# Mixing by three fp32r products from a W_out split on chip, with the entry affine moved into PSUM and a new order of the projections of chunk 1

## The chip, the cores and the metric

The kernel runs on one core of one Trainium2 chip. The metric is the device time of one execution in microseconds (us), lower is better. The core has TensorE (PE, with its weight loads as PEld), VectorE (DVE), ScalarE (ACT), GpSimd (POOL) and the queue engine SyncE (SP), which here only issues DMAs. ACT and POOL issue some DMAs too.

## The reference, cut to what matters

One decoder layer over 2048 tokens of width 1024, in float32: an entry LayerNorm, a combined projection, three causal mixers, the output projection W_out with a residual and a LayerNorm, a router, and a mixture of 32 experts with a last LayerNorm.

```python
h = layer_norm(x, ln_in_g, ln_in_b)
z = h @ w_in                                   # 1024 -> 2176 columns
a_gate_b, a_gate_c, a_val, b_val, b_gate, p_in = jnp.split(z, cuts, axis=-1)
y_a = a_gate_b * causal_depthwise_conv(a_gate_c * a_val, conv_a_w)            # 3 taps
v = causal_depthwise_conv(b_val * jax.nn.sigmoid(b_gate), conv_b_w) + conv_b_b  # 31 taps
y_b = jax.nn.silu(layer_norm(v, ln_conv_g, ln_conv_b))
y_c = multiscale_pool(p_in, pool_w, pool_scale)
mix = jnp.concatenate([y_a, y_b, y_c], axis=-1) @ w_out
h = layer_norm(DEEPNORM_ALPHA * h + mix, ln_mix_g, ln_mix_b)
expert_idx, gates = shared_router(h, router_w, router_b)
f = grouped_moe(h, expert_idx, gates, w_gate, w_up, w_down)
h = layer_norm(DEEPNORM_ALPHA * h + f, ln_ffn_g, ln_ffn_b)
```

## The kernel before, in words

The order of every engine's work is written out by hand; engines meet at semaphores alone, and each engine runs its list in order.

**Mixer.** The 2048 tokens go in four chunks of 512, numbered 0 to 3. For a chunk, `x_transposes` (L506) turns the normalised tokens so that the model width lies on partitions; ACT copies each of the eight transposed slices to `hT_hi` (rounded to fp32r) and DVE subtracts to get the rest, `hT_lo` (`hT_high` L777, `hT_low` L1012). `projection` then makes 17 tiles of z, each by 8 x 3 = 24 fp32r products of 128x128 by 512 columns (L525 to L527: high by high, high by low, low by high). The split weights `wsp` sit in a ring of 3 slots: in chunk 0 they are made on chip (ACT rounds, L748; POOL subtracts, L1399) and stored to DRAM; chunks 1 to 3 read them back, 1 MB for each tile (`load_split`, L400).

DVE does the long convolution, 31 taps of 3 instructions (L1026, L1029, L1033), with its sums in PSUM. The mean and variance over channels of its result are products with a matrix of ones on PE (L534, L540); DVE computes the inverse root on the full 128x512 tile by 11 instructions (`rsqrt`, L339 to L344), and normalises and gates (`conv_b_norm`). `conv_a` (L1045 to L1051) is the 3-tap convolution. In an iteration c of the main loop (1 to 3), PE does the 17 tiles of chunk c, with the mean and variance of chunk c-1 between them (`MEAN_AT`, `VAR_AT`) and, from c = 2, the routing transposes and logits (L583, L592) of chunk c-2; then it does the mixing of chunk c-1: `mix_half` (L561) is 8 fp32 products `yT` by `wout` for each of 4 token tiles and 2 column halves, 64 products for a chunk. `wout` is one resident 4 MB tile that SP loads after chunk 0. Between the halves PE transposes the slices of chunk c+1. DVE takes each half with the residual (`mix_take`, L1107), makes its statistics for each token tile (`mix_stats`), ACT normalises (`norm_mix`), POOL applies gain and offset (`affine_mix`, L1393, L1395). The entry LayerNorm's gain is DVE's (`gain_in`, L1008) and its offset POOL's (`affine_in`, L1388); the transposes wait for both.

**Tail of the mixer.** After the mixing of chunk 2 nothing is left for PE but the mean, the variance and the routing of chunk 2, and then the mixing and the routing of chunk 3. DVE's routing arithmetic for the first 12 token tiles lies between its takes of chunk 3. POOL writes 32 list entries by indirect DMAs (L1441), in four groups; the last two groups need the logits of chunk 3. Then it loads all lists (`idx_all`, L1485), gathers the first block's tokens (`xg`, L1465), and the experts begin.

**Experts.** For each expert six 1 MB pieces of weights are loaded, rounded by ACT (L898) and subtracted by DVE (L1282), and multiplied by three fp32r products (L665 to L667, L702 to L707). The pieces of expert 0 are loaded as soon as chunk 3's projections are done, and are split by DVE while POOL writes the last lists.

Of the kernel before, what the change touches and what calls it, by code (L numbers as in the profile page):

```python
# [41 lines left out]
RING = 3  # L42
RAW = 4
TAPS_FIRST = (4, 16)
TAPS_EARLY = (0, 3, 10, 20)
TAPS_MIX = (None, (4, 5, 7, 8, 10, 11, 12, 13), (10, 11, 12, 14, 15, 16, 17, 18), (21, 23, 25, 27, 29, 31, 31, 31))
# [4 lines left out]
NORM_AT = (None, 9, 6)  # L51
# [26 lines left out]
NPAR = RW0 + KD * E  # L78
# [51 lines left out]
Z_B = [("b", t, second, 2 * t + second) for t in range(TA) for second in range(2)]  # L130
Z_POOL = [("pool", t, 0, 2 * TA + t) for t in range(TP)]
Z_A = [("a", t, second, 2 * TA + TP + 2 * t + second) for t in range(TA) for second in range(2)]
Z_GATE = [("gate", t, 0, 4 * TA + TP + t) for t in range(TA)]
Z_FIRST = Z_B + Z_POOL + Z_A + Z_GATE
Z_NEXT = Z_POOL + Z_B + Z_GATE + Z_A


def z_tile(c, m):
    return (Z_FIRST if c == 0 else Z_NEXT)[m]


def pair_number(c, kind, t):
    return t + (0 if kind == "b" else TA)


def after_z(c, kind, t, second=0):
    return c * NZ + [z[:3] for z in (Z_FIRST if c == 0 else Z_NEXT)].index((kind, t, second)) + 1

# [5 lines left out]
def program(nc, x, w_in, w_out, w_gate, w_up, w_down, pool_w, params, rows, router_b, con, entry, pads, out):  # L154
# [29 lines left out]
    wout = ma("wout", [P, KD, D])  # L184
# [16 lines left out]
    bst = ma("bst", [P, 24])  # L201
# [5 lines left out]
    mixer.close()  # L207

# [70 lines left out]
        "conv_b_done", "conv_a_done", "pool_d_done", "mean_ready", "centred", "squares", "var_ready",  # L279
# [8 lines left out]
        "idx_ld", "xg_ld", "y_st",  # L288
# [5 lines left out]
    ] + [f"{n}{s}" for n in ("win_ld", "split_st") for s in range(RING)] + [f"raw_ld{r}" for r in range(RAW)] + [  # L294
# [42 lines left out]
    def rsqrt(chain, y, v, t, eps_of, eps=EPS):  # L337
# [3 lines left out]
        for _ in range(3):  # L341
            chain.step(V.scalar_tensor_tensor(t, y, -0.5, y, ALU.mult, ALU.mult))
            chain.step(V.tensor_tensor(t, t, v, ALU.mult))
            chain.step(V.scalar_tensor_tensor(y, t, 1.5, y, ALU.add, ALU.mult))  # L344
# [4 lines left out]
    X_BANKS = ((2, 3, 4, 5, 6, 7), (3, 4, 2), (0, 1), (0, 1))  # L349
# [10 lines left out]
    def pool_bank(c, t):  # L360
        return 2 if t == 0 else ((c + 1) * NZ + 1) % 2
# [7 lines left out]
    with nc.Block() as block:  # L369
# [3 lines left out]
        def _(sp):  # L373
# [19 lines left out]
            def load_split(c, m):  # L393
                g, tile = c * NZ + m, z_tile(c, m)[3]
                s, t = g % RING, tile % RING
                sp.wait_ge(S["z_ready"], g - RING + 1)
                if c == 1:
                    sp.wait_ge(S[f"split_st{s}"], 16 * len(range(s, NZ, RING)))
                    sp.wait_ge(S[f"split_st{t}"], 16 * (tile // RING + 1))
# [23 lines left out]
            sp.wait_ge(S["set_up"], 2)  # L423
# [15 lines left out]
            for m in range(NZ):  # L439
                load_split(1, m)  # L440
                if m == RING:
                    load_x(2)
                if 6 <= m < 6 + TPC:
                    load_res(0, m - 6)
                if m >= NZ - PADD // 2:
                    for i in range(2):
                        n = 2 * (m - (NZ - PADD // 2)) + i
                        sp.dma_start(list_dram.rearrange("(p i n) c -> i p n c", p=P, i=PADD)[n], pad[:]).then_inc(S["list_pad_st"], 16)
            for c in range(2, NC):
                for m in range(NZ):  # L450
                    load_split(c, m)
                    if m == RING - 1 and c + 1 < NC:
                        load_x(c + 1)
                    if m >= 5 and (m - 5) % 2 == 0 and (m - 5) // 2 < TPC:
                        load_res(c - 1, (m - 5) // 2)
# [1097 lines left out]
```

## Time and profile before

| | us |
|---|---|
| median of 3 runs (1743.01 to 1743.68) | 1743.04 |
| the profiled execution | 1744.92 |
| its span, first to last instruction | 1743.1 |

| stage, us from the span's start | length |
|---|---|
| entry | 0 to 32.5 |
| chunk 0: projections, transposes of chunk 1 | 32.5 to 139.4 |
| chunk 1: projections; mixing of chunk 0 | 139.4 to 239.7; to 298.2 |
| chunk 2: projections; mixing of chunk 1 | 298.2 to 408.6; to 467.0 |
| chunk 3: projections; mixing of chunk 2 | 467.0 to 577.4; to 632.3 |
| tail of the mixer; mixing and routing of chunk 3 | 632.3 to 752.0 |
| lists, first gather | 752.0 to 803.7 |
| experts; last LayerNorm | 803.7 to 1690; to 1743.1 |

A stage's bound is the engine that is busy all through it; a wait is read from the chain of work that ended last and from the timeline of the engine that waited. The records of neighbouring matmuls overlap, so a product's cost is the distance between two starts and not the duration of a record. One fp32 product leaves two records.

### The profile page before, as it was taken

How to read it: one execution, taken by the hardware profiler on the slowest of the kernel's cores; microseconds unless marked ns; L12 is line 12 of the kernel's file. 1: busy time of each engine (PE TensorE's matmuls, PEld its weight loads, DVE VectorE, ACT ScalarE, POOL GpSimd, SP SyncE). 2: the span in 40 equal slices, each digit the busy share in tenths (PEclk: the TensorE clock that was granted, in tenths of full speed). 3: DMA queues.
4: the chain of work that ended last, by engine and by line, in shares of the span. 5: the costliest groups of instructions: out<-in, count | busy, mean ns of one | idle time of the engine just before them, and what ended most of it. 6: DMA issues, size and time to landing. Idle time of an engine off the chain costs nothing.

```text
span 1743.1 us, 22596 instructions
## 1 busy us (share of the span) xinstructions
PE 1547.7 (89%) x6600; PEld 1172.5 (67%) x6601; DVE 1239.8 (71%) x1838; ACT 762.5 (44%) x832; POOL 658.3 (38%) x439
## 2 busy tenths in 40 slices
PE   3998999999999997825999999998999999998920
PEld 3777765885588553424878778777878878777820
DVE  4799587998768987563559566588354486588858
ACT  3321211221221021133668666687355577687823
POOL 3560312131210131464446344363234355463415
PEclk9999999999999998857999999999999999999965
DMA  7977551753076321118779957799656687799964
GB/s 275 380 283 304 209 182 49 262 196 145 25 253 206 145 96 50 49 50 263 254 265 363 334 193 246 250 371 378 199 193 204 205 294 267 265 367 378 352 244 181
DMA packets 132522, 401.87 MB, mean 231 GB/s; under 512 B 9584, under 2 KB 11120, under 8 KB 123632
## 3 DMA queue, kind: packets, MB, share of 16 engines
q1 hardware_dynamic: 110544, 324.20, 50.2%
q0 software_dynamic: 14992, 51.45, 11.9%
q10 hardware_dynamic: 6944, 25.69, 3.7%
q8 instruction: 22, 0.36, 0.1%
q14 instruction: 20, 0.16, 0.0%
HBM read 323.13 MB, written 78.71 MB: 231 GB/s over the span
## 4 chain that ended last, share of the span: by engine, by line
PE 71%; DVE 11%; DMA 10%; issue 3%; POOL 2%; ACT 2%; ACTq 0%; DVEq 0%; SPq 0%; POOLq 0%
PE bank L561 12%; PE bank L667 7%; PE bank L665 7%; PE bank L666 7%; PE bank L525 6%; PE bank L527 6%; PE bank L526 6%; PE bank L702 4%; PE bank L703 4%; PE bank L707 4%; DMA piece<-in_w_down 3%; DMA piece<-in_w_gate 3%; DVE w_lo L1282 2%; PE bank L592 2%; PE bank L689 1%
## 5 line engine op out<-in xcount | busy, mean ns | idle before, releaser
L1282 DVE TENSOR_TENSOR w_lo<-piece,w_hi 128x2048 fp32r<-128x2048 f32 x192 | 426.0, 2286 | 1.5 <-ACT w_hi L898 1.0
L898 ACT ACTIVATE w_hi<-piece 128x2048 fp32r<-128x2048 f32 x192 | 361.8, 1911 | 26.9 <-DMA piece<-in_w_down 17.1
L665 PE MATMUL bank<-w_hi,xT_hi 128*128 128x512 f32 x736 | 287.3, 390 | 2.0 <-DVE xT_lo L1286 2.0
L667 PE MATMUL bank<-w_hi,xT_lo 128*128 128x512 f32 x736 | 287.4, 391 | 0.0
L666 PE MATMUL bank<-w_lo,xT_hi 128*128 128x512 f32 x736 | 287.1, 390 | 0.0
L561 PE MATMUL bank<-wout,yT 128*128 128x512 f32 x512 | 229.2, 607 | 3.8 <-DVE res L1107 3.8
L1029 DVE SCALAR_TENSOR_TENSOR bank<-vbuf,par,bank 128x512 f32<-128x512 f32 x348 | 231.6, 750 | 0.1
L525 PE MATMUL bank<-hT_hi,wsp 128*128 128x512 f32 x544 | 217.6, 400 | 5.2 <-DMA wsp<-w_in_split 3.8
L527 PE MATMUL bank<-hT_hi,wsp 128*128 128x512 f32 x544 | 213.0, 392 | 0.0
L526 PE MATMUL bank<-hT_lo,wsp 128*128 128x512 f32 x544 | 212.9, 391 | 0.0
L561 PEld LDWEIGHTS bank<-wout,yT 128*128 128x128 f32 x512 | 99.0, 195 | 124.6 <-issue 119.1
L1469 POOL DMA_INDIRECT row_sums<-ysb,idx_s x49 | 131.5, 2685 | 86.1 <-ACT ysb L911 75.8
L1293 DVE TENSOR_TENSOR hh<-bank,sig 128x512 f32<-128x512 f32 x46 | 31.7, 689 | 181.3 <-ACT sig L917 181.3
L702 PE MATMUL bank<-w_hi,hhT_hi 128*128 128x512 f32 x368 | 148.8, 404 | 13.3 <-ACT hhT_hi L926 13.2
L665 PEld LDWEIGHTS bank<-w_hi,xT_hi 128*128 128x128 f32 x736 | 138.6, 188 | 31.1 <-issue 2.4
L666 PEld LDWEIGHTS bank<-w_lo,xT_hi 128*128 128x128 f32 x736 | 138.6, 188 | 28.7
L667 PEld LDWEIGHTS bank<-w_hi,xT_lo 128*128 128x128 f32 x736 | 138.5, 188 | 28.8
L703 PE MATMUL bank<-w_lo,hhT_hi 128*128 128x512 f32 x368 | 145.4, 395 | 0.0
L1463 POOL COPY idx_g<-idx_all 128x4 int32 x46 | 8.6, 186 | 327.8 <-PE bank L661 324.4
L525 PEld LDWEIGHTS bank<-hT_hi,wsp 128*128 128x128 f32 x544 | 102.8, 189 | 28.5 <-DMA wsp<-w_in_split 4.0
L526 PEld LDWEIGHTS bank<-hT_lo,wsp 128*128 128x128 f32 x544 | 102.8, 189 | 22.7 <-issue 1.9
L527 PEld LDWEIGHTS bank<-hT_hi,wsp 128*128 128x128 f32 x544 | 102.7, 189 | 21.8
(186 smaller groups left out, 2168.9 us busy)
## 6 DMA issues: line engine op xcount, KB each, us to landing
piece<-in_w_gate SPq DMA_DIRECT2D x64, 1024.0 KB, 8.2
piece<-in_w_up SPq DMA_DIRECT2D x64, 1024.0 KB, 11.3
piece<-in_w_down SPq DMA_DIRECT2D x64, 1024.0 KB, 13.2
wsp<-w_in_split SPq DMA_DIRECT2D x51, 1024.0 KB, 5.6
w_in_split<-wsp SPq DMA_DIRECT2D x17, 1024.0 KB, 5.5
res<-in_w_in SPq DMA_DIRECT2D x17, 512.0 KB, 8.3
xin<-in_x SPq DMA_DIRECT2D x16, 512.0 KB, 6.3
h_scratch<-xin ACTq DMA_DIRECT2D x16, 512.0 KB, 7.0
```

The costliest lines, as they stand in the source:

```text
L525: T.matmul(bank, hi[:, k, :], hT_hi[:, k, :], start=(k == 0), stop=False)
L526: T.matmul(bank, hi[:, k, :], hT_lo[:, k, :], start=False, stop=False)
L527: last = T.matmul(bank, lo[:, k, :], hT_hi[:, k, :], start=False, stop=(k == KD - 1))
L561: last = T.matmul(bank[:], yT[:, k, i * P:(i + 1) * P], wout[:, k, half * 512:(half + 1) * 512], start=(k == 0), stop=(k == KD - 1))
L665: T.matmul(bank, lhs_hi, rhs_hi, start=start, stop=False)
L666: T.matmul(bank, lhs_hi, rhs_lo, start=False, stop=False)
L667: return T.matmul(bank, lhs_lo, rhs_hi, start=False, stop=stop)
L702: T.matmul(bank, hhT_hi[:, k, :], w_hi[p][:, k % 2, cols], start=(k == 0), stop=False)
L703: T.matmul(bank, hhT_hi[:, k, :], w_lo[p][:, k % 2, cols], start=False, stop=False)
L898: A.activation(w_hi[p][:], piece[p][:], ACT.Copy).then_inc(S["w_hi_done"], 1)
L1029: ch.open(V.scalar_tensor_tensor(acc, src, w, acc, ALU.mult, ALU.add))
L1282: V.tensor_tensor(w_lo[p][:], piece[p][:], w_hi[p][:].bitcast(F32), ALU.subtract).then_inc(S["w_lo_done"], 1)
```

## The change

- **Mixing.** `wout` goes. W_out comes in 8 tiles of 512 KB (two 128-row blocks by 512 columns), through the same ring of split weights as the projections (now 5 slots; the room of `wout` pays for it and for `yhi`). ACT rounds a tile (`mix_high`), POOL subtracts (`mix_low`). `yT` is split too: `y_high` on ACT, `y_low` on POOL. PE does three fp32r products where one fp32 product was: `mix_tile` (chunks 0 and 1, a weight tile over all four token tiles, the four sums open in four banks) and `mix_rows` (chunks 2 and 3, row by row; the 8 tiles stay on chip, 5 in the ring and 3 in room that the projections no longer need, so these 3 are loaded once chunk 3's projections are done). The pieces of expert 0 overlap the ring in SBUF and are loaded when the mixing of chunk 3 is done.
- **Entry affine.** `gain_in` goes. PE transposes the tokens as soon as ACT has normalised them; ACT applies gain and offset to the transposed slice in PSUM (`hT_high`: two activations in a row for each slice). POOL does gain and offset for the residual copy. From chunk 2 on all slices pass through one bank.
- **Convolutions.** The first tap of both is ACT's (`first_tap_b`, `first_tap_a`). The inverse root of the variance is computed on 4 partitions by 128 and spread over the partitions by PE (`channel_variance`, `spread_rstd`). `mix_stats` handles four token tiles at once in chunks 0 and 1.
- **Order.** In iteration 1 (the second chunk) the z tiles come pool, a, b, gate; the positions of mean, variance and routing move, and so do the taps between the takes on DVE.
- **Lists.** In the tail, DVE splits expert 0's pieces only when all list entries have landed; POOL loads expert 0's lists first, SP the other 31 later, ahead of expert 1's pieces.

```diff
-RING = 3
+RING = 5
-MEAN_AT = (None, 7, 6, 4)
-VAR_AT = (None, 10, 8, 6)
+MEAN_AT = (None, 9, 6, 4)
+VAR_AT = (None, 11, 8, 6)
+SPREAD_AT = (None, 13, 10, 8)
+ROUTE_AT = 4
...
-    X_BANKS = ((2, 3, 4, 5, 6, 7), (3, 4, 2), (0, 1), (0, 1))
+    X_BANKS = ((2, 3, 4, 5, 6, 7), (3, 4, 2), (2,), (2,))
...
-            sp.dma_start(wout[:], w_out.rearrange("(k p) n -> p k n", p=P)).then_inc(S["wout_ld"], 16)
...
             sp.wait_ge(S["z_ready"], NC * NZ)
+            for r in range(RING, NM):
+                sp.dma_start(raw_weights(NC - 2, r), w_out[r].rearrange("p (k n) -> p k n", k=KD)).then_inc(S[f"wmix_ld{r - RING}"], 16)
+            for i in range(TPC):
+                load_res(NC - 1, i)
+            sp.wait_ge(S["mix_ready"], NC * TPC * 2)
             for p in range(PIECES):
                 load_piece(0, p)
-            for i in range(TPC):
-                load_res(NC - 1, i)
             sp.wait_ge(S["xg_ld"], 16)
+            lists = list_dram.rearrange("(p e b) c -> p e b c", p=P, e=E)
+            sp.dma_start(idx_all[:, 1:, :, :], lists[:, 1:, :, :]).then_inc(S["idx_rest"], 16)
...
+            def mix_tile(c, r):
+                g = ring_at(c + 1, NZ + r)
+                half, q = r // 4, r % 4
+                pe.wait_ge(S["mw_low"], c * NM + r + 1)
+                pe.wait_ge(S["y_low"], c * KD + 2 * (q + 1))
...
+                    for n, k in enumerate(PAIRS[q]):
+                        cols = slice(n * CHUNK, (n + 1) * CHUNK)
+                        y_hi, y_lo = yhi[:, k, i * P:(i + 1) * P], yT_lo[:, k, i * P:(i + 1) * P]
+                        T.matmul(bank, y_hi, hi[:, cols], start=(q == 0 and n == 0), stop=False)
+                        T.matmul(bank, y_hi, lo[:, cols], start=False, stop=False)
+                        last = T.matmul(bank, y_lo, hi[:, cols], start=False, stop=(q == 3 and n == 1))
...
+            def spread_rstd(c):
+                pe.wait_ge(S["b_rstd"], c + 1)
+                for i in range(TPC):
+                    last = T.matmul(psum[VAR][:, i * P:(i + 1) * P], con_s[0:TPC, ID0 + i:ID0 + i + 1].to_broadcast([TPC, P]), rs[0:TPC, 0, 0:P],
+                                    start=True, stop=True)
...
             def hT_high(c, j):
+                bank = psum[x_bank(c, j)][:]
                 act.wait_ge(S["x_turned"], c * KD + j + 1)
-                A.activation(hT_hi[:, j, :], psum[x_bank(c, j)][:], ACT.Copy).then_inc(S["hT_high"], 1)
+                if c > 0:
+                    A.activation(bank, bank, ACT.Identity, bias=par_col(BI0 + j), scale=par_col(GI0 + j)).then_inc(S["x_scaled"], 1)
+                    act.wait_ge(S["x_scaled"], (c - 1) * KD + j + 1)
+                A.activation(hT_hi[:, j, :], bank, ACT.Copy).then_inc(S["hT_high"], 1)
...
             dve.sem_inc(S["hh_ready"], CREDIT["hh_ready"])
+            dve.wait_ge(S["list_st"], 16 * 2 * NT)
             for p in range(PIECES):
                 split_low(0, p)
-            dve.wait_ge(S["list_st"], 16 * 2 * NT)
...
+                    pool.wait_ge(S["x_turned"], (c + 1) * KD)
+                    Q.tensor_tensor(xin[:, i, :], xin[:, i, :], rowp[:, 0, :], ALU.mult).then_inc(S["scaled1"], 1)
...
+            def mix_low(c, r):
+                w = mix_weights(c - 1, r)
+                pool.wait_ge(S["mw_high"], (c - 1) * NM + r + 1)
+                Q.tensor_tensor(w[:, 1], raw_weights(c - 1, r), w[:, 0].bitcast(F32), ALU.subtract).then_inc(S["mw_low"], 1)
```

## Rows read from the trace of the kernel before

**Rows 1.** The page: the chain that ended last, its shares of the span by engine
```profile
PE 71%; DVE 11%; DMA 10%; issue 3%; POOL 2%; ACT 2%; ACTq 0%; DVEq 0%; SPq 0%; POOLq 0%
```
**Rows 2.** Busy us by stage: PE, PEld, DVE, ACT, POOL; clock, DMA share, GB/s
```profile
298.20:408.60 110.40, 110.40 (x521) 90.12 (x521) 105.84 (x172) 25.29 (x41) 25.31 (x13) 1.00 0.61 210
577.40:632.30 54.90, 54.90 (x129) 24.32 (x129) 47.24 (x106) 4.32 (x4) 16.00 (x7) 1.00 0.31 115
665.10:752.00 86.90, 77.61 (x219) 40.40 (x218) 45.50 (x156) 11.88 (x18) 34.95 (x25) 0.85 0.12 46
```
**Rows 3.** The chain in order of time: mixing of chunk 2, logits of a tile
```profile
330.80 1.71 PE bank L592 x16
577.40 54.93 PE bank L561 x128
```
**Rows 4.** The chain in the experts: token slices as stationary operand, four fp32r products
```profile
823.44 0.91 PE bank L707 x4
```
**Rows 5.** Timeline of ACT: evacuations of the first two z tiles of chunk 1
```profile
147.49 0.60 ACT L740 ACTIVATE pbuf<-bank 128x512 f32<-128x512 f32 x1 [11.21 <-PE bank L527]
152.93 0.60 ACT L740 ACTIVATE pbuf<-bank 128x512 f32<-128x512 f32 x1 [4.84 <-PE bank L527]
```
**Rows 6.** The chain: POOL's part of a split weight tile; the loads for chunk 1
```profile
107.68 2.37 POOL wsp L1399
117.03 22.34 DMA wsp<-w_in_split
```
**Rows 7.** Timeline at the start of chunk 1: ACT, then PE
```profile
130.44 1.56 ACT L777 ACTIVATE hT_hi<-bank 128x512 fp32r<-128x512 f32 x3
...
139.42 0.79 PE L525 MATMUL bank<-hT_hi,wsp 128*128 128x512 f32 x1 [3.77 <-DMA wsp<-w_in_split]
```
**Rows 8.** Groups of instructions, 300 to 469 us, DVE and POOL: busy us, mean ns
```profile
L1029 DVE SCALAR_TENSOR_TENSOR bank<-vbuf,par,bank 128x512 f32<-128x512 f32 x102 | 67.9, 749 | 0.0
L1008 DVE TENSOR_TENSOR xin<-xin,rowp 128x1024 f32<-128x1024 f32 x4 | 9.0, 2300 | 0.0
L343 DVE TENSOR_TENSOR nwt<-nwt,nwv 128x1 f32<-128x1 f32 (+1 forms) x15 | 2.4, 160 | 0.5
L1388 POOL TENSOR_TENSOR xin<-xin,rowp 128x1024 f32<-128x1024 f32 x4 | 12.5, 3148 | 3.0 <-DVE xin L1008 3.0
L1393 POOL TENSOR_TENSOR res<-res,rowp 128x1024 f32<-128x1024 f32 x4 | 9.5, 2370 | 47.6 <-ACT res L785 47.6
```
**Rows 9.** Timeline of DVE: conv_a of chunk 0, conv_a and inverse root of chunk 3
```profile
191.15 4.06 DVE L1048 SCALAR_TENSOR_TENSOR yT<-ubuf,par,yT 128x512 f32<-128x512 f32 x6
...
639.64 8.26 DVE L1048 SCALAR_TENSOR_TENSOR yT<-ubuf,par,yT 128x512 f32<-128x512 f32 x6
...
649.75 0.68 DVE L339 TENSOR_SCALAR rs<-bank 128x512 f32<-128x512 f32 x1
...
657.51 1.89 DVE L1095 TENSOR_TENSOR cb<-cb,rs 128x512 f32<-128x512 f32 x3
```
**Rows 10.** Timeline of PE: the last mixing of chunk 3
```profile
720.35 15.68 PE L561 MATMUL bank<-wout,yT 128*128 128x512 f32 x32
```
**Rows 11.** Timeline of POOL: the last list entries, then the load of the lists
```profile
773.45 0.97 POOL L1441 DMA_INDIRECT token_lists<-entry_s,slot_i  x1 [0.30 <-issue]
774.72 2.16 POOL L1441 DMA_INDIRECT token_lists<-entry_s,slot_i  x1 [0.31 <-issue]
...
781.59 1.90 POOL L1441 DMA_INDIRECT token_lists<-entry_s,slot_i  x1 [0.30 <-issue]
785.35 0.58 POOL L1485 DMA_DIRECT2D idx_all<-token_lists  x1 [1.86 <-DMA token_lists<-entry_s,slot_i]
```
**Rows 12.** Timeline of DVE: splitting expert 0's pieces, and its first tokens
```profile
773.75 13.30 DVE L1282 TENSOR_TENSOR w_lo<-piece,w_hi 128x2048 fp32r<-128x2048 f32 x6 [0.19 <-DVE blocks_i L1274]
801.56 1.36 DVE L1286 TENSOR_TENSOR xT_lo<-bank,xT_hi 128x512 fp32r<-128x512 f32 x2 [14.51 <-ACT xT_hi L902]
```
**Rows 13.** The chain: expert 1's first pieces, issued when the first tokens have landed
```profile
800.68 14.90 DMA piece<-in_w_gate
```

More of the change, by code:

```diff
@@ L538, in channel_variance @@
                 pe.wait_ge(S["squares"], (c + 1) * TA)
-                for t in range(TA):
-                    last = T.matmul(psum[VAR][:], onesd[:], sq[:, t, :], start=(t == 0), stop=(t == TA - 1))
+                for i in range(TPC):
+                    for t in range(TA):
+                        last = T.matmul(psum[VAR][0:TPC, 0:P], sel[:, TPC - 1 - i:2 * TPC - 1 - i], sq[:, t, i * P:(i + 1) * P],
+                                        start=(i == 0 and t == 0), stop=(i == TPC - 1 and t == TA - 1))
@@ L553, in mix_half @@
-            def mix_half(c, i, half):
-                if i == 0 and half == 0:
-                    pe.wait_ge(S["conv_a_done"], (c + 1) * TA)
-                    pe.wait_ge(S["y_done"], (c + 1) * TA)
-                    pe.wait_ge(S["yc_done"], (c + 1) * TP)
-                wait(pe, "mix_taken", (c * TPC + i - 1) * 2 + half + 1)
-                bank = psum[MIX + half]
-                for k in range(KD):
-                    last = T.matmul(bank[:], yT[:, k, i * P:(i + 1) * P], wout[:, k, half * 512:(half + 1) * 512],
-                                    start=(k == 0), stop=(k == KD - 1))
+                T.matmul(psum[pool_bank(c, t)][:], pw[:, t, :], dp[:, t, :], start=True, stop=True).then_inc(S["pool_y_ready"], 1)
@@ L814, in _ @@
                 norm_first(i)
-            for m in range(RING):
+            for m in range(AHEAD):
                 split_win(m)
@@ L1146, in _ @@
-                conv_b(c, range(done))
-                pool_windows(c)
-                for i in range(TPC):
-                    if i == TPC - 1 and c + 1 < NC:
-                        hT_low(c + 1, 6)
-                        hT_low(c + 1, 7)
-                    for half in range(2):
-                        conv_b(c, range(done, taps[2 * i + half]))
-                        done = taps[2 * i + half]
-                        mix_take(c - 1, i, half)
-                    mix_stats(c - 1, i)
-                    if i < TPC - 1 and c + 1 < NC:
-                        hT_low(c + 1, 2 * i)
-                        hT_low(c + 1, 2 * i + 1)
+                if c > 1:
+                    conv_a(c - 1)
@@ L1407, in _ @@
                 affine_in(0, i)
-            for m in range(RING):
+            for m in range(AHEAD):
                 split_win(m)
@@ L1452, in _ @@
             list_entries(1, 1)
-            for i in range(TPC):
-                pool.wait_ge(S[f"h2_st{i}"], 32 * NC)
-            pool.wait_ge(S["list_st"], 16 * 2 * NT)
             def gather(j, source):
```

654 lines of the change are left out of this document (469 added, 185 removed).

## The prediction

> **What bounds the kernel now.** The shares of the chain of waits come first: PE carries most of it [rows 1]. Then busy time by stage, since an average mixes stages. From chunk 2's projections to the end of its mixing PE is busy all the time and at full clock, while DVE reaches 105.8 of 110.4 us in a projection stage and 47.2 of 54.9 in a mixing stage, and ACT and POOL stay far below [rows 2]. So in the chunks PE sets the time with DVE close behind, and an edit there is worth what it takes from PE. The tail is of another kind: in the 86.9 us of chunk 3's mixing and routing PE works 77.6 us at a mean clock of 0.85 and DVE 45.5 [rows 2]; each waits for the other in turn. Before the experts PE does nothing, and POOL's lists, a gather and DVE set the time [rows 11, 12]. The experts themselves (886 us) are not touched but for their start.
>
> **The price of a product.** A chunk's mixing is 64 fp32 products in 54.93 us, 0.858 each [rows 3]. A z tile is 24 fp32r products, and tile follows tile after 5.44 us [rows 5], 0.227 each, the change of bank included. With token slices as stationary and weights as moving operand, as the new mixing has them, four take 0.91 [rows 4], the same. Three of them replace one fp32 product: 0.68 for 0.858. The new mixing has 192 per chunk, 8 x 5.44 = 43.5 us, so **11.4 us less for each chunk** in which PE is the bound. The Trainium skill (Floating Point Precision) says that true fp32 takes four passes through the array. By that count three products for one save a quarter, 13.7 of 54.9; the rows give 11.4, as 0.227 is a little over a quarter of 0.858, and the sum uses the rows.
>
> **Chunks 0 to 2, PE.**
> - Mixing: 3 x 11.4 = -34.2.
> - The variance keeps 12 products of a quarter of the columns each, in place of three; logits show that 16 records of even 32 columns take 1.71 us, 0.107 per record [rows 3]. 24 records of 128 columns are then some 2.6 us, about what the full variance costs now. The spreading is new: 4 products, 8 records, 0.86 us. Three times: +2.6.
> - Transposes and pool maps are the same work, only at other places; one of the two maps of chunk 3 now lies within the mixing of chunk 2: +0.9.
> - From chunk 2 on the slices of the entry go through one bank: transpose, ACT, ACT, DVE, and only then the next. Each needs some 3 us plus up to two taps of DVE (six instructions at 67.9 / 102 = 0.67 us, 4 us [rows 8]), and has a mixing tile of 5.44 us beside it. The last slices are closer (2.7 us); I take 0.5 us of stall for each of two chunks, bounds 0 and 5: +1.0.
>
> **The start of chunk 1.** Now three things stand there: the loads, 4 MB of W_out ahead of the split tiles (22.3 us in the chain [rows 6]); the transposes; and a wait of 3.77 us for the load, after which the first tile is evacuated at 147.49 rather than some 5.5 us after 139.42 [rows 5, 7]: PE comes out of the pause at the lower of its two levels for 11 products. The change takes W_out out of the queue, so the wait goes. What is late next is ACT: ahead of its first slice (130.44 now [rows 7]) it gets three first taps of conv_a and two more copies of the pool maps, about 2.5 us, and each slice needs two activations in a row, 1.3 to 1.4 us instead of 0.5. Eight slices end at about 143.5, the first tile at 144.5: -2.8 (bounds -5 and +3; with such gaps the clock may stay low for some tiles). Behind this, DVE starts conv_a of chunk 0 and has 21 taps left (it had 15), 42 us, before the mean, which PE asks for after tile 9, 49 us after tile 0. With 6 us for conv_a that fits by 1 us; with POOL's new affine beside it (next part) it is 4 us late. I take +2, bounds 0 and 8. Together -0.8.
>
> **What POOL, ACT and DVE get.** POOL gets, for chunk 2 as an example: 4 gains (4 x 2.37 [rows 8]), 8 weight splits of 2.37 [rows 6], 8 splits of y at half of that. With the 25.3 and 16.0 us that it has now in such stages [rows 2] this is some 79 us of the 158 that the chunk then takes: it hides, as the splits of a weight tile have 5.44 us each. ACT gets some 24 us to the 25.3 and 4.3 that it has [rows 2]. DVE loses the gain (9.0 us [rows 8]), most of the inverse root (7.8 us from 649.75 to 657.51 [rows 9], against 11 instructions of about 0.2 on a small tile [rows 8]), the first taps, and the small steps of three of four `mix_stats` (13 each at about 0.2 us [rows 8], 8 us): some 150 us [rows 2] fall to 125. So DVE stays under PE. Each weight tile of the chunks 2 and 3 that stays on chip costs nothing after its split; the three loaded late (1.5 MB) have 11 us of mixing before they are needed.
>
> Where both POOL and DVE work from SBUF, they hold each other up. conv_a's six instructions took 4.06 us with POOL idle and 8.26 with POOL at work [rows 9], POOL's offset 3.15 us beside the gain against 2.37 alone [rows 8]. The Trainium skill (SBUF, section Who interferes with whom) has this as an exclusive lock, for a DVE instruction with two SBUF inputs while a GpSimd one reads SBUF. The change more than doubles POOL's work in the chunks; this is a rival below.
>
> **The tail of the mixer.** From the end of chunk 2's mixing (632.3) to that of chunk 3 (720.35 + 15.68 = 736.0 [rows 10]) it is 103.7 us now. After: the inverse root gives 5.6, the first tap about 1, but the spreading is queued on PE behind the routing of tile 2, the sigmoid still stands before the routing of tile 3 on ACT, and y must be split (3 ACT copies, 3 POOL subtractions). I follow the lists of the engines and get a start of the mixing 29.6 us after 632.3 instead of 32.8. Then 8 x 5.44 = 43.5; 3.5 more in the first half tile, which runs at the low clock and waits for y's low part; 2 x 4 for the routing of two tiles that now lies between (1.7 of logits [rows 3], transposes, hand-offs to ACT); 1.3 for the prefix sums. With three banks in turn PE need not wait for DVE's takes, whose 45.5 us [rows 2] lie beside it. Sum 85.9: **-17.8** (bounds -8, if DVE's steps of routing still hold PE up as now, and -24). The last tile's affine on POOL is now queued behind 12 list entries: +1.8 (0 to 4).
>
> **Lists and the first expert.** DVE no longer splits pieces while POOL writes lists. Four entries follow each other after 2.3 us instead of 1.27 (774.72 to 781.59 against 773.45 to 774.72 [rows 11]) and the last is longer by 0.9: -3.9. Then DVE's splitting, hidden now, is in the open: from the lists (785.35) 13.3 + 1.4 + 0.5 = 15.2 us to the first product, where it is 18.35 now (803.7), as the gather of expert 0 alone no longer waits for all lists: -3.1 (bounds -5 and +1). Expert 0's pieces are loaded after the last mixing; 6 MB need about 20 us, and 45 are left before the lists end: nothing. Expert 1's first pieces, in the chain for 14.9 us [rows 13], are queued behind 1 MB of lists: +2 (0 to 5).
>
> **Sum.** -34.2 + 2.6 + 0.9 + 1.0 - 0.8 - 17.8 + 1.8 - 7.0 + 2.0 = -51.5. The profiled execution took 1744.9, its span is 1743.1, and the median of the runs 1743.0, so the sum is set against 1743.0: **1691.5 us**.
>
> **Rivals.**
> 1. *POOL and DVE block each other.* For: [rows 9] shows 4.2 us lost on six instructions, and the chunks keep about 15 DVE instructions with two SBUF inputs outside the taps beside twice the POOL work. Against: the taps, most of DVE's work, read their sum from PSUM and keep a mean distance of 0.67 us through stages in which POOL works too [rows 8]. Price: 4 to 6 us before each of three means, as the slack there is 1, 4 and 3 us, and 8 in the tail: +20, 1711. By the page's rule of a full block, this is what would happen. Chance 0.22.
> 2. *The tail gives more.* PE and DVE fit together better and the clock stays up: another -12 there, 1680. Chance 0.13.
> 3. *The tail gives nothing but the products.* The chain of y on DVE, ACT and PE stays as long as it is, and half of the last 11.4 is lost to waits: -6 instead of -17.8, with some stalls in the chunks, 1703 to 1725. Chance 0.11 beyond rival 1.
> 4. *Slower: W_out's tiles are not ready.* A streamed tile can be loaded only when its slot's product is done; load (about 5 us), ACT 1.1 and POOL 2.4 make some 8.5 us. If POOL comes to it late, because its list of affine steps is in order ahead of the splits, PE waits for each of 16 streamed tiles. From 3.2 us per tile the whole gain is gone; fully exposed it is 16 x 8.5 = 136, 1828. Against: five slots let four loads run ahead, and POOL is busy for half the time. Chance 0.03.
> 5. *It does nothing*, as DVE and not PE sets the chunks: within 0.2%, 0.02. Against: PE has no idle time there at all [rows 2].
>
> **How the numbers follow.** The forecast as summed, 1684 to 1702, has 0.49. Its own costs reach from -24 to +8 in the tail and the stalls; with rival 1 and part of 2 and 3 the range is 1679 to 1716, which leaves out about 2 in 10. About 0.2% (3.5 us) can be told from no change. Faster by more: 0.95; within: 0.02; slower: 0.03.
>
> **What would show it.** The mixing tile of 24 products at 5.44 us, in three chunks PE busy without a gap; the chunk 2 period (start of projections to the end of mixing) at about 158 us; the first evacuation of chunk 1 at 144 to 145; the last mixing's end 86 us after that of chunk 2; list entries at 1.27; the first expert's product 15 us after the last list landed. It is wrong if PE waits for `mw_low`, for the mean, or at the start of chunks 2 and 3, or if the clock is below 1 in the chunks.

## The result, and the profile after

The changed kernel takes 1753.75 us (median of 4 runs, 1753.09 to 1754.42), the kernel before in the same comparison 1743.19: ratio 1.0063, interval 1.0048 to 1.0078. It is **10.6 us slower**, where 51.5 us less were forecast. The profiled execution has a span of 1751.3 us against 1743.1. Everything below is measured on such spans.

The page of the changed kernel: busy time by engine, and the shares of the chain that ended last.

```profile
PE 1523.9 (87%) x6960; PEld 1231.8 (70%) x6961; DVE 1220.7 (70%) x1696; ACT 837.0 (48%) x936; POOL 793.9 (45%) x507
...
PE 55%; DVE 25%; DMA 8%; issue 5%; POOL 3%; ACT 3%; ACTq 0%; DVEq 0%; POOLq 0%; SPq 0%
```

The chain is the first thing to read. In [rows 1] PE held 71% of it and DVE 11%; now it is 55% and 25%. The experts are the same work in both, so these shares have moved ahead of them. Busy time by stage of the changed kernel (us of the stage, then PE, PEld, DVE, ACT, POOL; clock, DMA share, GB/s); the stages are chunk 1's projections, mixing of chunk 0, chunk 2's projections, mixing 1, chunk 3's projections, mixing 2, and from there to the end of mixing 3:

```profile
137.50:250.70 113.20, 103.67 (x449) 82.49 (x448) 92.77 (x132) 26.39 (x39) 40.89 (x22) 0.94 0.50 186
250.70:301.10 50.40, 50.24 (x229) 39.65 (x227) 43.51 (x67) 20.68 (x29) 21.74 (x14) 1.00 0.44 147
301.10:415.90 114.80, 111.10 (x543) 91.23 (x544) 90.61 (x150) 36.88 (x57) 62.97 (x31) 1.00 0.63 229
415.90:474.30 58.40, 51.59 (x230) 40.77 (x228) 50.01 (x66) 19.01 (x26) 20.20 (x11) 0.94 0.30 109
474.30:591.60 117.30, 112.54 (x542) 91.80 (x543) 86.67 (x137) 32.58 (x53) 62.31 (x31) 0.99 0.58 206
591.60:640.70 49.10, 46.99 (x195) 37.30 (x193) 47.72 (x69) 8.16 (x8) 22.97 (x10) 0.97 0.12 43
640.70:744.60 103.90, 83.64 (x381) 65.96 (x380) 79.31 (x206) 26.19 (x43) 42.05 (x24) 0.84 0.22 82
```

The same stages of the kernel before, each measured from its first product as here (so the borders lie up to 1.2 us off those of the table of stages), took 100.2, 59.7, 109.1, 59.8, 109.0, 55.1 and 103.7 us, and PE was busy all through the first six. Of the 11.4 us that a mixing was to save, mixing 0 gives 9.3, mixing 2 gives 6.0 and mixing 1 only 1.4; the three projection stages are longer by 13.0, 5.7 and 8.3, and the tail gives nothing (+0.2). The start of chunk 1 (139.4 to 137.5) gives 1.9. What PE waited for in these 620 us (in total, times, longest):

```profile
PE bank L628 <- DVE cb L1255: 15.7, 3, 9.5
PE bank L598 <- DVE hT_lo L1231: 9.3, 6, 6.6
PE bank L628 <- DVE res L1334: 9.2, 1, 9.2
PE bank L746 <- ACT xin L1005: 9.1, 6, 3.0
PE bank L713 <- POOL wsp L1672: 2.1, 1, 2.1
```

L628 is the mean over channels, which needs conv_b complete; L598 turns the entry of the next chunk through the single bank; `res L1334` is the last take of a mixing. Three of the five name DVE, 34.2 us in all. For the tiles of W_out PE waits 2.1 us in all.

**What holds DVE up.** The timeline of DVE at conv_a of chunk 0, and at the statistics of the mixed rows at the start of chunk 2:

```profile
140.42 16.96 DVE L1265 SCALAR_TENSOR_TENSOR yT<-ubuf,par,yT 128x512 f32<-128x512 f32 x6
...
302.59 2.47 DVE L1339 BATCH_NORM_STATS2 bst<-res 128x6 f32<-128x512 f32 x4
...
305.55 2.41 DVE L379 TENSOR_SCALAR nwv<-mv 128x4 f32<-128x4 f32 x1
308.00 2.31 DVE L380 TENSOR_SCALAR rstd<-nwv 128x4 int32<-128x4 int32 x1
310.35 0.16 DVE L382 SCALAR_TENSOR_TENSOR nwt<-rstd 128x4 f32<-128x4 f32 x1
310.54 2.25 DVE L383 TENSOR_TENSOR nwt<-nwt,nwv 128x4 f32<-128x4 f32 x1
```

And POOL in the same stretch, its new entry affine:

```profile
303.05 2.40 POOL L1658 TENSOR_TENSOR xin<-xin,rowp 128x1024 f32<-128x1024 f32 x1
305.53 2.40 POOL L1660 TENSOR_TENSOR xin<-xin,rowp 128x1024 f32<-128x1024 f32 x1
307.89 2.40 POOL L1658 TENSOR_TENSOR xin<-xin,rowp 128x1024 f32<-128x1024 f32 x1
310.36 2.41 POOL L1660 TENSOR_TENSOR xin<-xin,rowp 128x1024 f32<-128x1024 f32 x1
```

Steps on so few numbers took 0.16 us each in [rows 8] (there 128 x 1), and the same twelve steps on 128 x 4 take 2.3 us together in `pool_entry_small` below, where POOL's instructions are short. Here they take 13.0, as five of them take 2.3 each. Such a step ends when a POOL instruction of 2.40 ends: 305.55 + 2.41 = 307.96 against 305.53 + 2.40 = 307.93. The operation need not be long, and not have two tensor inputs either (L379 has one): it waits until the POOL instruction ends. Not every DVE instruction does: the four `BATCH_NORM_STATS2`, which also read SBUF, lie beside POOL's instructions from 303.05 on and take 0.6 each, in `pool_entry_small` 2.46 together. At conv_a six instructions take 16.96 us instead of 4.06 [rows 9], and there POOL is slowed too (its 2.40 become 2.7 to 2.85 at 142.75 to 156.91). The taps that add into PSUM (L1251) keep a distance of 0.66 us beside such POOL work (27 of them in 17.86 us from 318.54 on). In what follows this mutual waiting is called the lock.

### The profile page after: what moved, and what is told of

The parts are those of the page before. It is cut to its first block, busy times and chain, and to the rows that moved or that the text cites. A ratio compares the mean times of both kernels' runs of the same rounds, so it can differ in the third digit from the quotient of the medians.

```text
span 1751.3 us, 23410 instructions
## 1 busy us (share of the span) xinstructions
PE 1523.9 (87%) x6960; PEld 1231.8 (70%) x6961; DVE 1220.7 (70%) x1696; ACT 837.0 (48%) x936; POOL 793.9 (45%) x507
## 4 chain that ended last, share of the span: by engine, by line
PE 55%; DVE 25%; DMA 8%; issue 5%; POOL 3%; ACT 3%; ACTq 0%; DVEq 0%; POOLq 0%; SPq 0%
DVE bank L1251 7%; PE bank L829 7%; PE bank L828 7%; PE bank L827 7%; PE bank L864 4%; PE bank L865 4%; PE bank L869 4%; PE bank L619 4%; PE bank L621 3%; PE bank L620 3%; DMA piece<-in_w_gate 3%; DVE w_lo L1552 3%; DMA piece<-in_w_down 2%; PE bank L746 1%; PE bank L676 1%
## 5 line engine op out<-in xcount | busy, mean ns | idle before, releaser
L1122 ACT ACTIVATE w_hi<-piece 128x2048 fp32r<-128x2048 f32 x192 | 362.4, 1912 | 27.5 <-DMA piece<-in_w_down 16.7
L1251 DVE SCALAR_TENSOR_TENSOR bank<-vbuf,par,bank 128x512 f32<-128x512 f32 x336 | 223.8, 750 | 0.1
L864 PE MATMUL bank<-w_hi,hhT_hi 128*128 128x512 f32 x368 | 148.7, 404 | 12.4 <-ACT hhT_hi L1150 12.3
L896 ACT ACTIVATE raw<-bank 128x512 f32<-128x512 f32 x48 | 28.6, 596 | 196.2 <-PE bank L621 180.5
L1135 ACT ACTIVATE ysb<-bank,idx_all 128x512 f32<-128x512 f32 x92 | 63.1, 685 | 101.5 <-PE bank L869 73.3
## 6 DMA issues: line engine op xcount, KB each, us to landing
piece<-in_w_up SPq DMA_DIRECT2D x64, 1024.0 KB, 11.4
```

Of the source, the lines that this page charges most:

```text
L864: T.matmul(bank, hhT_hi[:, k, :], w_hi[p][:, k % 2, cols], start=(k == 0), stop=False)
L1122: A.activation(w_hi[p][:], piece[p][:], ACT.Copy).then_inc(S["w_hi_done"], 1)
L1251: ch.open(V.scalar_tensor_tensor(acc, src, w, acc, ALU.mult, ALU.add))
```

## The experiments

All were compared with the kernel before on their own chip, where it took 1741.8 to 1744.2 us (median) with a spread of some 5 us either way; a ratio is to that. Where the runs scatter, stages of the profiled executions are compared; a stage that an edit leaves alone repeats well (mixing 0 has 50.5 us in all of these runs that keep its products).

**1. Is PE the bound?** `m_two` leaves out the third product of the mixing (low part of y with high part of W_out), in all four chunks, so its output lacks that term. The diff shows the edit for chunks 0 and 1; chunks 2 and 3 have the same one in `mix_rows`.

```diff
-                        T.matmul(bank, y_hi, lo[:, cols], start=False, stop=False)
-                        last = T.matmul(bank, y_lo, hi[:, cols], start=False, stop=(q == 3 and n == 1))
+                        last = T.matmul(bank, y_hi, lo[:, cols], start=False, stop=(q == 3 and n == 1))
```

> Leaves out the third product (low part of y by high part of W_out): 64 products less in each chunk's mixing, 14.5 us of TensorE in each of four chunks, all other work the same; the output is a little less exact. Theory 1 (after the change VectorE and not TensorE sets the time of the chunks): the four mixings together give at most 25 us of these 58, the gaps ahead of transposes, means and takes grow instead: 1729 to 1745. Theory 2 (TensorE is still the bound and its waits are separate accidents): at least 45 of 58 us, below 1709.

1741.91 us, ratio 0.9984 (0.9972 to 0.9996). 58 us of PE work bring 11.8. What PE waited for:

```profile
PE bank L598 <- DVE hT_lo L1226: 18.5, 11, 10.6
PE bank L741 <- ACT xin L1000: 16.7, 6, 10.5
PE bank L628 <- DVE res L1329: 16.2, 1, 16.2
PE bank L628 <- DVE cb L1250: 15.9, 3, 9.7
```

The same three waits for DVE have grown from 34.2 to 50.6 us, and that for ACT's copies ahead of the logits from 9.1 to 16.7. PE's products alone don't set the time of the changed kernel's mixer.

**2. Is it POOL's new work?** `pool_entry_small` cuts the entry affine of chunks 1 to 3 to one column (the residual rows then lack gain and offset). `pool_gate` changes no work: POOL only begins it later. `taps16` gives DVE six taps ahead of the start of chunk 1, when it has time.

```diff
-                    Q.tensor_tensor(xin[:, i, :], xin[:, i, :], rowp[:, 0, :], ALU.mult).then_inc(S["scaled1"], 1)
+                    w = slice(0, 1)
+                    Q.tensor_tensor(xin[:, i, w], xin[:, i, w], rowp[:, 0, w], ALU.mult).then_inc(S["scaled1"], 1)
                     pool.wait_ge(S["scaled1"], (c - 1) * TPC + i + 1)
-                Q.tensor_tensor(xin[:, i, :], xin[:, i, :], rowp[:, 1, :], ALU.add).then_inc(S["h_ready"], 1)
+                w = slice(0, D if c == 0 else 1)
+                Q.tensor_tensor(xin[:, i, w], xin[:, i, w], rowp[:, 1, w], ALU.add).then_inc(S["h_ready"], 1)
```

```diff
             for c in range(1, NC):
+                if c == 1:
+                    pool.wait_ge(S["conv_a_done"], TA)
+                else:
+                    pool.wait_ge(S["mix_stat"], c - 1)
                 for i in range(TPC):
                     affine_in(c, i)
```

```diff
-TAPS_FIRST = (4, 10)
+TAPS_FIRST = (4, 16)
```

> POOL's gain and offset of the entry for chunks 1 to 3 work on one column instead of 1024 (left out: the affine of the residual copy, so the residual is off by the gain of 1 +- 0.02). 24 instructions of 2.4 us go from POOL, VectorE's work is the same. Theory 1 with POOL as the cause: the small steps of the statistics at the start of chunks 2 and 3 fall from 2.3 us to 0.2, conv_a of chunk 0 from 17 us to 4, the wait of 9.5 us ahead of the first mean goes; 15 to 30 us less than 1753.75. Rival (VectorE is late because of the order of its own list, POOL does not matter): within 4 us of 1753.75.

> No work changes: POOL only starts the entry affine of chunk 1 when conv_a of chunk 0 is done, and that of chunks 2 and 3 when the statistics of the rows are done. Theory 1 with POOL as the cause: VectorE gets back 13 us in chunk 1 and 10 to 12 us at the start of chunks 2 and 3, POOL loses 5 to 8 us in each and has room for it: 12 to 28 us less than 1753.75. Rival: POOL now is later and nothing is gained, 1753 to 1762.

> Six taps of the long convolution (18 instructions, 12 us of VectorE) go back from behind the transposes of chunk 1 to ahead of them, where VectorE stood idle. If the wait of 9.5 us ahead of the first mean is VectorE's lateness in chunk 1, it goes, and with it the slow clock behind it: 9 to 14 us less than 1753.75, if nothing later takes it back. If it is POOL's lateness (halo, products) that comes next, less than 4 us.

`pool_entry_small` gives 1763.22 us, ratio 1.0117 (1.0094 to 1.0139), which says nothing by itself: with other residual rows the tokens fill 48 expert blocks instead of 46. Up to the experts it can be read: the first expert's product starts at 789.60 instead of 812.73, **23.1 us sooner**, for work that isn't PE's.

`pool_gate` gives 1740.38 us, ratio 0.9985 (0.9976 to 0.9995), 13.4 less than the changed kernel and in the lower part of the 12 to 28 expected. The timeline of DVE at the start of chunk 1:

```profile
140.44 4.06 DVE L1265 SCALAR_TENSOR_TENSOR yT<-ubuf,par,yT 128x512 f32<-128x512 f32 x6
144.42 1.89 DVE L1269 TENSOR_TENSOR yT<-yT,gb 128x512 f32<-128x512 f32 x3
146.22 13.91 DVE L1251 SCALAR_TENSOR_TENSOR bank<-vbuf,par,bank 128x512 f32<-128x512 f32 x21
```

16.96 us are 4.06 again, and PE's three waits for the mean (15.7 us) are gone from the list. It has a price that shows in that list too: PE now waits 8.4 us for the rows that POOL scales ahead of the routing (`res L1667`, twice).

`taps16` gives 1744.52 us, ratio 1.0002 (0.9986 to 1.0018), -9.2: the first wait of 9.5 us goes and the other two stay (6.2 us). conv_a still takes 16.96 us in this run, so the lock costs PE only what DVE lacks of room.

**3. The second place.** In mixing 2 PE still waits 10.4 us for the last take in `pool_gate`. DVE in that stage, and POOL beside it:

```profile
582.68 2.73 DVE L1297 TENSOR_TENSOR rs<-rs 64x524 f32<-64x524 f32 x1
585.45 5.60 DVE L1284 SCALAR_TENSOR_TENSOR dp<-rs,con_s,pbuf 64x512 f32<-64x512 f32 x2
591.09 2.79 DVE L1295 TENSOR_TENSOR rs<-pbuf 128x526 f32<-128x526 f32 x1
593.91 2.78 DVE L1299 TENSOR_TENSOR rs<-rs 128x524 f32<-128x524 f32 x1
596.73 0.70 DVE L1300 TENSOR_TENSOR rs<-rs 128x520 f32<-128x520 f32 x1
```

```profile
582.04 5.65 POOL L1672 TENSOR_TENSOR wsp<-wraw,wsp 128x1024 fp32r<-128x1024 f32 x2
587.65 8.48 POOL L1672 TENSOR_TENSOR wmix<-wraw,wmix 128x1024 fp32r<-128x1024 f32 x3
```

POOL's weight splits end at 596.13, and from 596.73 on the same kind of step takes 0.70 instead of 2.8. `windows` moves these nine instructions (the sliding sums of the pool branch; 18.3 us from 581.4 on) behind four taps in chunk 2, and behind four taps and two takes in chunk 3; `gate_windows` does that on top of `pool_gate`.

```diff
-                if c > 1:
-                    pool_windows(c)
...
+                        if c > 1 and j == 1:
+                            pool_windows(c)
...
                         mix_take(c - 1, i, half)
                         half_stats(c - 1, i, half)
+                        if n == 1:
+                            pool_windows(c)
```

> The changed kernel with POOL's entry affine held back as in pool_gate, and with the sliding sums of the pool branch (nine DVE instructions from SBUF) moved in the lists of chunks 2 and 3: behind the first four taps and one or two takes of the loop instead of ahead of it, so that they come after POOL's last weight splits. In pool_gate those sums stand from 581.4 to 599.8 us in chunk 3 with steps of 2.8 us while POOL splits five weight tiles of 2.4 us each; once POOL is done the same steps take 0.70. Theory (the two engines hold each other up and DVE sets the last mixing of chunk 2, where PE then waits 10.4 us for the last take): the sums take 8 us instead of 18, PE's wait falls to under 3 us, and the first expert's product comes at about 792 instead of 800.3: total 1731 to 1733. Rival (DVE sets that stage by its own list, the lock only shifts idle time): no change within 1.5 us.

> The changed kernel with the sliding sums alone moved behind four taps (chunks 2 and 3), POOL's entry affine left where it is. In the changed kernel these sums have steps of 2.8 us beside POOL's splits (413 to 426 and 593 to 606 us) where they take 0.70 beside an idle POOL. Theory: the two places of collision are independent, so this gives by itself what it gave on top of the held-back affine: PE's wait of 9.2 us ahead of chunk 3's mean falls to under 3 us, 7 to 9 us in all, 1745 to 1747. Rival (the stall only moves): under 2 us.

`gate_windows` gives **1732.62 us, ratio 0.9944 (0.9923 to 0.9964)**: faster than both kernels, 21 us under the changed one, with not an instruction of work less, as expected (1731 to 1733). Its DVE, where these sums now take 7.5 us:

```profile
593.87 0.69 DVE L1295 TENSOR_TENSOR rs<-pbuf 128x526 f32<-128x526 f32 x1
594.59 0.70 DVE L1297 TENSOR_TENSOR rs<-rs 64x524 f32<-64x524 f32 x1
595.33 1.53 DVE L1284 SCALAR_TENSOR_TENSOR dp<-rs,con_s,pbuf 64x512 f32<-64x512 f32 x2
```

PE's wait for the last take is 3.0 us. `windows` alone gives 1749.35, ratio 1.0024 (1.0004 to 1.0044): 4.4 less than the changed kernel, where 7 to 9 were expected. In both pairs the stage from mixing 2 to chunk 3's mean shortens by the same 8.2 us (58.3 to 50.1), so in that stage the one collision doesn't depend on the other; without the gate a part of the gain is lost again elsewhere.

**4. Is PE the bound once the two are apart?** `gate_windows_two` is `gate_windows` without the third product (the diff of `m_two` added; that term is missing in its output).

> gate_windows with the third product (low part of y with the high part of W_out) left out of the mixing: 58 us less PE work over four chunks (64 of 192 products of 0.227 in each). From the changed kernel the same cut gave 11.8 us of 58, as PE then waited for DVE (18.5 us for the entry's low parts, 16.2 for the last take, 15.9 for the means). Theory: with POOL and DVE apart, PE is still not the bound in the mixings of chunks 1 and 2, because DVE has 48 to 52 us of work there without any collision; only chunk 0's and chunk 3's mixing give their 14.5 each in part: 18 to 30 us less than gate_windows, 1703 to 1715. If PE were the bound throughout (rival): 50 to 58 less, under 1683. If DVE's list sets everything: under 12 less.

1719.53 us, ratio 0.9860 (0.9838 to 0.9882): 13.1 less than `gate_windows`, of 58 us of PE work. That is below the range of the theory and just above "DVE's list sets everything". The waits:

```profile
PE bank L598 <- DVE hT_lo L1226: 17.3, 11, 8.9
PE bank L741 <- ACT xin L1000: 16.7, 6, 10.5
PE bank L628 <- DVE res L1329: 13.5, 1, 13.5
PE bank L732 <- POOL res L1664: 12.7, 4, 4.7
```

So the lock is one cause, and behind it stands another: with a product less PE waits for DVE, ACT and POOL instead. Their own lists and the hand-overs between them are nearly as long as PE's three products.

**5. DVE's idle time, and three smaller things.** `x_early` loads chunk 3's rows two tiles sooner, as DVE stands idle 12.4 us for them. `best1` puts `pool_gate`, `taps16`, `x_early`, the change of experiment 6 and a shorter queue ahead of POOL's last affine together; `best2` adds a later routing; `gate_windows_turn` is `gate_windows` with POOL's affine steps of entry and mixed rows in turns of two and the two changes of the tail.

```diff
-                    if m == 12 and c + 1 < NC:
+                    if m == 10 and c + 1 < NC:
                         load_x(c + 1)
...
-ROUTE_AT = 4
+ROUTE_AT = 6
...
-            list_entries(0, 0)
+            list_entries(0, 0, range(0, 9))
             affine_mix(NC - 1, 3)
+            list_entries(0, 0, range(9, 12))
```

> The changed kernel with the rows of chunk 3 loaded two tiles earlier in chunk 2 (after tile 10 of the load list instead of 12, some 11 us). DVE stands idle for 12.4 us at 353.8 to 366.2 for these rows. If DVE's own list sets the time of chunk 1's last part and chunk 2 (the theory), then most of these 11 us come back in the chain of chunk 1's branch b and the taps of chunk 2: 3 to 8 us less in all. If PE or the lock of POOL and DVE alone sets it (rival), DVE makes up its idle time later and nothing changes, within 1 us.

> Four edits to the changed kernel together: POOL waits for conv_a of chunk 0 ahead of the entry affine of chunk 1 and for the mixed rows' statistics ahead of that of chunks 2 and 3 (alone: -13.4 us), 16 taps ahead of the first conv_a instead of 10 (alone: -9.2), the lists of expert 0 loaded ahead of POOL's fills, the rows of chunk 3 two tiles earlier, and the last affine on POOL after 9 list entries rather than 12. The two first remove the same stall of 9.5 us before the first mean, so they don't add up: together some -15; the tail gives -2.5 and -2, the rows -2. Theory: 1732, so faster than both kernels. Rival (DVE is the bound from chunk 1 to the tail whatever is moved): not under 1738.

> As the kernel with the five edits together, with the routing of chunks 0 and 1 two tiles later in the next chunk (from tile 6 instead of 4). With POOL held back PE waits 8.4 us in two places for the rows that POOL scales ahead of the routing. Later routing covers that wait: another -4 to -8 us if PE is the bound there, nothing if DVE is.

> As gate_windows, and on POOL two entry tiles, two tiles of mixed rows, two entry tiles, two of mixed rows instead of four and four (chunks 2 and 3), the lists of expert 0 loaded ahead of POOL's fills, the last affine after 9 list entries. PE waits 8.4 us for the rows ahead of the routing in pool_gate; theory: 4 to 8 us of that go: 1726. Rival (DVE bound in chunks 2 and 3): as gate_windows.

`x_early`: 1754.75, ratio 1.0074 (1.0053 to 1.0094), no gain. DVE's idle time has only moved. In the changed kernel it has:

```profile
366.23 1.29 DVE L1209 BATCH_NORM_STATS2 bst<-xin 128x6 f32<-128x512 f32 x2 [12.38 <-DMA xin<-in_x]
...
381.34 1.89 DVE L1319 TENSOR_TENSOR cb<-cb,bank 128x512 f32<-128x512 f32 x3 [1.27 <-PE bank L642]
```

and in `x_early`:

```profile
355.30 1.29 DVE L1209 BATCH_NORM_STATS2 bst<-xin 128x6 f32<-128x512 f32 x2 [0.89 <-DMA xin<-in_x]
...
367.04 0.28 DVE L379 TENSOR_SCALAR rs<-bank 4x128 f32<-4x128 f32 x1 [3.13 <-PE bank L635]
...
381.94 1.88 DVE L1319 TENSOR_TENSOR cb<-cb,bank 128x512 f32<-128x512 f32 x3 [6.50 <-PE bank L642]
```

DVE has the rows 11 us sooner and then waits for PE's variance (L635) and spreading (L642), which stand at fixed tiles in PE's list. So DVE comes to its next work no sooner (381.94 against 381.34). `best1`: 1741.26, ratio 0.9998 (0.9988 to 1.0009). It is `pool_gate` again (the first expert's product at 799.7 against 800.3): `taps16` and the gate remove one and the same stall, and its other edits add nothing that can be seen. `best2`: 1742.64, ratio 1.0005 (0.9989 to 1.0020). The mean of chunk 1 comes 8.6 us sooner (326.9 against 335.5), the mixing behind it 1.6 later (405.6 against 404.0): PE's wait of 3.6 us for POOL's rows is gone, and it waits 4.0 for ACT's copies ahead of the logits instead, and in chunk 3 7.4 for ACT's squares ahead of the variance. `gate_windows_turn`: 1733.02, ratio 0.9934 (0.9914 to 0.9954), the same as `gate_windows`. There too PE's 10.0 us for POOL's rows are gone, and 4.7 for ACT's squares are new. None of the four brought what was expected of it, and `x_early`, `best2` and `gate_windows_turn` show the same thing: a wait that is taken away in these stages comes back at the next thing that another engine has to give.

**6. The start of the experts.** POOL issues the load of the lists 4.4 us after the last list entry (789.98 to 794.36) where it was 1.9 us. `tail_order` puts the fills and the register load behind that load, where they were.

```diff
             for i in range(TPC):
                 pool.wait_ge(S[f"h2_st{i}"], 32 * NC)
+            pool.wait_ge(S["list_st"], 16 * 2 * NT)
+            lists = list_dram.rearrange("(p e b) c -> p e b c", p=P, e=E)
+            Q.dma_start(idx_all[:, 0, :, :], lists[:, 0, :, :]).then_inc(S["idx_ld"], 16)
             Q.tensor_copy(idx_s[:], pad[:, 0, :]).then_inc(S["idx_copied"], 1)
...
             n = pool.value_load(blocks_i[0:1, 0:1], min_val=1, max_val=MAXB)
-            pool.wait_ge(S["list_st"], 16 * 2 * NT)
-            lists = list_dram.rearrange("(p e b) c -> p e b c", p=P, e=E)
-            Q.dma_start(idx_all[:, 0, :, :], lists[:, 0, :, :]).then_inc(S["idx_ld"], 16)
```

> The changed kernel with one difference on POOL ahead of the first expert: the block counts are read, the two index copies, the fill of ysb and the first store of row_sums are done after the load of expert 0's lists is issued, not before. Theory: in the changed kernel POOL is done with the last list entry at 789.98 and issues that load only at 794.36, 4.4 us later; before it was 1.9 us (783.49 to 785.35). These 2.5 us stand on the path, so the first expert's product comes 2.5 us sooner after the last list entry (20.3 instead of 22.75 us), and the whole time falls by 2.5. Rival: the load of the lists is waited for by its own data anyway (the last entries must have landed), and the register load of 2.3 us moves behind the gather: no change within 0.5 us.

1753.4 us, ratio 1.0064 (1.0039 to 1.0090): nothing of the 2.5 us expected. POOL's timeline of that run:

```profile
793.22 0.58 POOL L1790 DMA_DIRECT2D idx_all<-token_lists  x1 [1.77 <-DMA token_lists<-entry_s,slot_i]
...
794.91 2.26 POOL L1792 COPY idx_h<-pad 128x8 int32<-128x8 int32 x1
...
798.33 2.52 POOL L1771 DMA_INDIRECT row_sums<-ysb,idx_s  x1 [0.28 <-POOL ysb L1793]
...
804.62 2.19 POOL L1767 DMA_INDIRECT xg<-h_scratch,idx_g  x1 [0.85 <-POOL idx_g L1765]
```

The load is issued 1.8 us after the last entry, as it was before. But the copy of 128 x 8 numbers that took 0.18 us in the kernel before takes 2.26, the store 2.52 instead of 1.65, the gather's issue 2.19 instead of 1.00, since DVE splits expert 0's pieces at that very time (six in 13.30 us from 792.63 on). The fill between them, which only writes, keeps its 0.95 us. Behind the last entry the load goes out 2.6 us sooner than in the changed kernel, but the gather is issued 13.2 us behind it in both. It is the lock once more, in the other direction.

## Why the prediction was wrong, point by point

**The step that failed** is in the part on POOL, ACT and DVE: "POOL ... it hides" and "So DVE stays under PE", and with it rival 5 at 0.02 because "PE has no idle time there". That PE was never idle before says who set the time before, not how far behind the next one is. In the changed kernel PE waits 34.2 us for DVE up to the end of the last mixing, and without 58 us of its products only 11.8 come back. Two things were missing in it.

- *The lock, rival 1.* Its mechanism was right: the means come late (9.5, 2.2 and 4.0 us), and so does the last take ahead of the tail. The rows at 305 us show that DVE waits until POOL's instruction is done, as the page of the Trainium skill says that was cited for it, "SBUF — State Buffer", section "Who interferes with whom". The prediction drew on it for instructions with two SBUF inputs only; the same section also names `tensor_scalar` among those that can take the shared ports, in a two-port mode, and L379 and L380, which are of that kind, wait here too (that they ran in that mode isn't shown). The mechanism was priced at +20, and what `gate_windows` removes of it is worth 21 us; but rival 1's time, 1711, missed by 43 as well, as it kept the forecast for all the rest. What was wrong was its chance of 0.22: [rows 9] already had 8.26 us for 4.06. The argument against it, that most of DVE's work is taps which add into PSUM, holds for the taps but not for the rest: conv_a lost 12.9 us, the twelve small steps at the start of chunk 2 10.7 (taken as 0.2 each, a saving of 8 us in the forecast), the sliding sums of chunk 3 10.8 (in `pool_gate`).
- *DVE's load, and its place between the others.* The forecast had 125 us per chunk for a PE period of 158. Chunk 2's two stages show 90.6 + 50.0 = 140.6, and with the collisions mostly gone (`gate_windows`) still 91.9 + 43.0 = 134.9, in a period of 115.8 + 57.0 = 172.8. The rest of DVE's period, 37.9 us, is nearly all waiting: 22.6 for ACT, 11.5 for rows of x, 1.9 for PE. A chain through DVE, ACT and PE with such gaps can set the time with DVE at 78% busy; a sum of busy times doesn't show that. `x_early` shows that such a gap can't be closed by itself.

**Term by term**, before against after, and with `gate_windows` where collisions are removed:

| term | forecast | changed kernel | gate_windows |
|---|---|---|---|
| start of chunk 1, up to its first mixing | -0.8 | +11.1 | -1.3 |
| mixing 0 | -10.5 | -9.3 | -9.2 |
| chunk 2's projections, mixing 1 | -10.0 | +4.3 | +3.9 |
| chunk 3's projections, mixing 2 | -9.1 | +2.3 | +0.7 |
| tail, end of mixing 2 to end of mixing 3 | -17.8 | +0.2 | -5.7 |
| from there to the first expert's product | -5.2 | +0.5 | +0.5 |
| experts | +2.0 | -0.9 | -0.7 |
| sum | -51.4 | +8.2 | -11.8 |

(The forecast's lines 2 to 4 are -11.4 each with what it added for the spread, 0.9, the single bank, 0.5, and a map, 0.9.) What held: a product's price, nearly (0.233 us from start to start in mixing 0 instead of 0.227, 1.3 us more in a chunk); 24 variance products in 2.78 us (2.6), the spreading in 1.15 (0.86). The first tile of chunk 1 is evacuated at 144.48 where 144.5 was forecast, but not by the forecast's working: the last slice is ready at 140.5 and not at 143.5, and the tile, begun at 137.51, takes the rest for its own products. Too small was the stall of the single bank, 0.5 us for a chunk with a bound of 5: in mixing 1 PE waits 6.6 us for DVE there, and 5.0 in `gate_windows`.

**The tail.** The start of the last mixing was forecast 29.6 us after the end of mixing 2 and came after 45.2 (640.7 to 685.9; 32.8 before). 9.2 of it is the wait for DVE's last take. Behind it PE is at the lower of its two clock levels for much of the stretch (its granted clock is 0.70; from 632.3 to 665.1 of the kernel before it was 0.76): six products of the mean take 5.46 us instead of 2.7, the variance 4.4 instead of 2.8. The last mixing itself, 58.7 us with the routing in it, was forecast at 56.3: that part of the term is nearly right.

**Lists and first expert**, forecast -7.0 and +1.8, +2. Entries follow each other after 1.27 us, so the last eight take 9.9 us instead of 13.8: -4.0 (forecast -3.9). The first of these eight comes 1.9 us later behind the last mixing (+1.8, for the last tile's affine); that the affine is the reason was not shown. Wrong is "as the gather of expert 0 alone no longer waits for all lists: -3.1". The load for expert 0 alone takes 4.8 us, that for all took 5.1; from its issue to the first transposes it is 14.3 us in both kernels. And 2.7 more pass from the last entry to the first product. POOL's list and the lock with DVE's splits, both on this stretch, make them up between them: `tail_order` puts the load ahead, and what stood before it costs as much behind it.

**What stays open.** How much of the other 41 us (from 1732.6 to the forecast 1691.5) lies in DVE's instructions and how much in hand-overs to ACT wasn't separated; `gate_windows_two` only shows that most of it isn't PE's products. In the list of `gate_windows` there are 10.0 us for rows scaled by POOL, 9.1 for ACT ahead of logits, and 7.8 for the low parts of the entry.

## What to carry to other kernels

Before work is moved to an idle engine, look at which memory both engines read: here POOL had half its time free, and each of its long instructions still stopped DVE's tensor-tensor and tensor-scalar instructions that worked from SBUF alone, however small. Put such POOL work beside DVE's PSUM work, by a wait or by order; that alone, with the sliding sums moved, turned 10 us of loss into 11 us of gain without a change of work. And when the bound engine is relieved, follow the next engine's list with its waits through one period, as its busy share doesn't tell when it becomes the bound.

## What the runs showed of the hardware that wasn't expected

- A DVE step on 128 x 4 numbers, 0.16 us alone, takes 2.25 to 2.41 us beside POOL's 2.40, with one tensor input as with two, while `BATCH_NORM_STATS2` on 128 x 512 numbers keeps 0.6; and an int32 copy of POOL, 0.18 us alone, takes 2.26 beside a DVE split of 2.2. Such a step ends with the other's instruction (307.96 against 307.93 us).
- Taps with their sum in PSUM keep 0.66 us beside the same POOL work (27 of them in 17.86 us while POOL ran its affine steps).
- After 9.5 us without work PE came back at the lower of its two levels: six products in 5.49 us where `gate_windows` has 2.7.

```profile
202.93 5.49 PE L628 MATMUL bank<-cb,onesd 128*128 128x512 f32 x6 [9.53 <-DVE cb L1255]
```
